# Small vectors as three packed arrays, identity and token tiles loaded first, constants and compression weights later, in a two-block transformer kernel

**Trace summary.** The page is one execution under the profiler, slowest core; times in us unless marked ns, Lnnn a source line. Parts: engine busy times, 40 slices in busy tenths (PEclk is TensorE's granted clock), DMA queues, the critical chain, the costliest instruction groups (busy, mean ns, idle before and its releaser), DMA issues.

```text
span 986.8 us, 11334 instructions
## 1 busy us (share of the span) xinstructions
PE 855.6 (87%) x4398; PEld 684.7 (69%) x4398; DVE 567.3 (57%) x875; ACT 455.3 (46%) x718; POOL 65.9 (7%) x115
## 2 busy tenths in 40 slices
PE   0999788799978877998999669999999999999991
PEld 0677686667768656996774468888877777777770
DVE  0183564318356447763332656444557888888885
ACT  2225454322545435463221225344446777777762
POOL 1213002021300200002110000000000000000000
PEclk9999897999989798998558779999999999999996
DMA  9365224326222241542010164255446998998941
GB/s 257 120 231 91 90 98 82 128 59 232 84 98 87 106 155 37 171 171 85 1 44 0 44 255 171 103 218 191 171 171 243 353 341 322 359 341 317 363 172 43
DMA packets 72964, 162.94 MB, mean 165 GB/s; under 512 B 28496, under 2 KB 40784, under 8 KB 68816
## 3 DMA queue, kind: packets, MB, share of 16 engines
q1 hardware_dynamic: 63440, 155.96, 44.9%
q10 hardware_dynamic: 9312, 5.74, 2.7%
q0 software_dynamic: 160, 0.52, 0.2%
HBM read 161.17 MB, written 1.05 MB: 164 GB/s over the span
## 4 chain that ended last, share of the span: by engine, by line
PE 81%; DVE 9%; ACT 5%; issue 2%; SPq 1%; DMA 1%; POOL 0%; ACTq 0%; DVEq 0%; POOLq 0%
PE bank L734 14%; PE bank L1085 12%; PE bank L1087 11%; PE bank L1086 11%; PE bank L757 4%; PE bank L758 4%; PE bank L759 4%; PE bank L789 3%; PE bank L773 2%; PE bank L774 2%; PE bank L775 2%; PE bank L1026 2%; PE bank L806 2%; DVE unit_low L1203 2%; PE bank L1066 2%
## 5 line engine op out<-in xcount | busy, mean ns | idle before, releaser
L1203 DVE TENSOR_TENSOR unit_low<-weight_ring,unit_high 128x1024 fp32r<-128x1024 f32 x256 | 310.2, 1225 | 151.6 <-ACT unit_high L1677 148.7
L1677 ACT ACTIVATE unit_high<-weight_ring 128x1024 fp32r<-128x1024 f32 x256 | 269.1, 1064 | 178.6 <-PE bank L1087 121.4
L1085 PE MATMUL bank<-unit_high,sorted_high 128*128 128x512 f32 x320 | 129.6, 405 | 5.4 <-DVE unit_low L1203 5.3
L1086 PE MATMUL bank<-unit_low,sorted_high 128*128 128x512 f32 x320 | 126.9, 397 | 0.0
L1087 PE MATMUL bank<-unit_high,sorted_low 128*128 128x512 f32 x320 | 126.8, 396 | 0.0
L757 PE MATMUL bank<-tokens_high,unit_high 128*128 128x256 f32 x320 | 93.2, 291 | 5.8 <-DVE unit_low L1203 5.8
L734 PE MATMUL bank<-weight_ring,normed_T 128*128 128x296 f32 (+4 forms) x320 | 94.3, 453 | 1.7 <-DVE normed_T L1199 1.7
L758 PE MATMUL bank<-tokens_low,unit_high 128*128 128x256 f32 x320 | 91.5, 286 | 0.0
L759 PE MATMUL bank<-tokens_high,unit_low 128*128 128x256 f32 x320 | 91.4, 286 | 0.0
L734 PEld LDWEIGHTS bank<-weight_ring,normed_T 128*128 128x128 f32 x320 | 60.2, 190 | 31.4 <-issue 15.9
L1085 PEld LDWEIGHTS bank<-unit_high,sorted_high 128*128 128x128 f32 x320 | 60.5, 189 | 24.6 <-issue 5.6
(11 more groups left out here) (255 smaller groups left out, 1179.0 us busy)
## 6 DMA issues: line engine op xcount, KB each, us to landing
weight_ring<-in_w_gate SPq DMA_DIRECT2D x16, 2048.0 KB, 7.7
weight_ring<-in_w_up SPq DMA_DIRECT2D x16, 2048.0 KB, 8.1
weight_ring<-in_w_down SPq DMA_DIRECT2D x16, 2048.0 KB, 8.1
weight_ring<-in_w_in SPq DMA_DIRECT2D x12, 2048.0 KB, 8.6
weight_ring<-in_w_out SPq DMA_DIRECT2D x6, 2048.0 KB, 7.9
weight_ring<-in_w_in SPq DMA_DIRECT2D x4, 1536.0 KB, 8.4
weight_ring<-in_w_in SPq DMA_DIRECT2D x4, 1024.0 KB, 7.4
weight_ring<-in_w_in SPq DMA_DIRECT2D x2, 1184.0 KB, 8.2
```

The source lines that it names most:

```text
L1085: pe.matmul(dst[:, :], t_hi, w_hi, start=first, stop=False)
L1086: pe.matmul(dst[:, :], t_hi, w_lo, start=False, stop=False)
L1203: return V.tensor_tensor(out_, whole, high.bitcast(F32), ALU.subtract)
L1677: return nc.scalar.activation(out_, in_, func, **kw)
```

**Timings so far.**

| | before |
|---|---|
| median of 3 runs | 991.34 us (989.31 to 993.34) |
| the profiled execution | 988.63 us |
| its span in the trace | 986.8 us |
| TensorE matmul busy | 855.6 us, 87% of the span |
| TensorE's share of the chain that ended last | 81% |
| VectorE, ScalarE, GpSimd busy | 567.3, 455.3, 65.9 us |
| mean granted TensorE clock | 0.914 of full speed |
| DMA | 162.94 MB in 72,964 packets, 28,496 of them under 512 B |

**Computes.**

```python
def rmsnorm(x, g):
    xf = x.astype(jnp.float32)
    y = xf * lax.rsqrt(jnp.mean(xf * xf, axis=-1, keepdims=True) + EPS)
    return (y * g.astype(jnp.float32)).astype(x.dtype)
...
    def compress(tok, w):
        blocks = tok[:, cmp_idx] + pe_cmp
        return blocks.reshape(B, n_cmp, CMP_LEN * HEAD_DIM) @ w
...
def _hybrid_mixer(h, w_in, b_in, conv_w, conv_b, a_log, d_skip, ssd_norm_g, w_out):
    bsz, s, _ = h.shape
    proj = jnp.einsum('bsd,de->bse', h, w_in) + b_in
    z, xbc, dt_raw, q, k, v, f_raw = _split_cols(proj, IN_SIZES)
    xbc = jax.nn.silu(_causal_dwconv(xbc, conv_w, conv_b))
...
def _hier_moe(h, rg_w, rg_b, re_w, re_b, w_gate, w_up, w_down):
...
    g_logits = (hf @ rg_w + rg_b).astype(jnp.float32)
...
    e_all = (jnp.einsum('td,gde->tge', hf, re_w) + re_b).astype(jnp.float32)
```

**Patch.** The 10 vector loads and the four pooling blocks of the first block become one array of 32 columns and one of ready-made pooling blocks, and the 21 vector loads of the second block become one of 382 columns; the host packs them by layout alone. Each has a semaphore of its own. The identity is loaded ahead of the other constants, whose load is issued after the first squares. Each token tile has a semaphore. Position rows and compression weights are split: the rows are issued after the inverse root, the weights after the first copy of the transposed tokens. Waits on constants and zeroed memory move behind the first transposes, and a one-column square root is issued ahead of the squares.

```diff
+        small = Region(sb("small_vectors", 792), 792)
...
-            for dst, src in pairs:
-                eng.dma_start(dst, src, allow_slow_non_contiguous=True).then_inc(small_loaded, 16)
-            eng.wait_ge(zeroed, ZEROED)
-            for dst, src in blocks_:
-                eng.dma_start(dst, src, allow_slow_non_contiguous=True).then_inc(small_loaded, 16)
...
-                sp.dma_start(x[:, tt, :], a["x"][0, tt * P:(tt + 1) * P, :]).then_inc(x_loaded, 16)
+                sp.dma_start(x[:, tt, :], a["x"][0, tt * P:(tt + 1) * P, :]).then_inc(x_loaded[tt], 16)
+            sp.dma_start(packed1_f, a["layer_vectors"][:, :]).then_inc(small_loaded, 16)
             for n, (s, job, pieces) in enumerate(loads):
-                if n == 1:
-                    load_layer_vectors(sp)
+                if n == SLOTS:
+                    sp.dma_start(pw[:, :, :, :].rearrange("p a b c -> p (a b c)"), a["pool_blocks"][:, :])\
+                        .then_inc(pool_w_loaded, 16)
                 if job is not None:
                     wait_filled(sp, job)
                 for dst, src in pieces:
                     sp.dma_start(dst, src).then_inc(slot_here[s], 16)
                 if n == 2 * SLOTS:
-                    load_second_vectors(sp)
+                    sp.dma_start(packed2_f, a["second_vectors"][:, :]).then_inc(small2_loaded, 16)
...
             def pool_product(l):
                 pe.wait_ge(pooled.sem, pooled.at(l, 1))
+                pe.wait_ge(pool_w_loaded, 16)
...
-            pe.wait_ge(const_loaded, 16)
-            pe.wait_ge(zeroed, ZEROED)
+            pe.wait_ge(ident_loaded, 16)
             for l in range(LAYERS):
...
-                pe.wait_ge(cmp_loaded, 64 * (l + 1))
+                pe.wait_ge(pe_loaded, 32 * (l + 1))
                 transposes((l, "peT"), [pe2[0:32, :, :].rearrange("p a b -> p (a b)")], rows=32)
...
                 pe.wait_ge(blocks.sem, blocks.at(l, 1))
+                pe.wait_ge(cmp_loaded, 32 * (l + 1))
                 ps = [claim((l, name)) for name in ("kcmp", "vcmp")]
...
-            dve.wait_ge(const_loaded, 16)
-            dve.wait_ge(small_loaded, SMALL)
-            dve.wait_ge(zeroed, ZEROED)
+            dve.wait_ge(small_loaded, 16)
             for l in range(LAYERS):
...
                 hT_split.fire(low_of(xg_lo[:, :, :], hT[:, :, :], xg_hi[:, :, :]))
+                dve.wait_ge(const_loaded, 16)
+                dve.wait_ge(zeroed, ZEROED)
...
-            act.dma_start(cst[:, :], a["shape_constants"][:, :]).then_inc(const_loaded, 16)
+            act.dma_start(cst[:, 0:P], a["shape_constants"][:, 0:P]).then_inc(ident_loaded, 16)
+
+            def load_positions(l):
+
+                for n in range(2):
+                    act.dma_start(pe2[0:32, n, :], a["pe_cmp"][l]).then_inc(pe_loaded, 16)
 
             def load_cmp(l):
 
                 for n, name in enumerate(("w_cmp_k", "w_cmp_v")):
-                    act.dma_start(pe2[0:32, n, :], a["pe_cmp"][l]).then_inc(cmp_loaded, 16)
                     act.dma_start(wcmp[n * HD:(n + 1) * HD, :, :], a[name][l].rearrange("(k d) e -> d k e", d=HD))\
                        .then_inc(cmp_loaded, 16)
...
                 if l == 0:
-                    act.wait_ge(x_loaded, 16 * TT)
+                    act.wait_ge(ident_loaded, 16)
+                    step(run(warm, ident[:, 0:1], ACT.Sqrt))
...
                 for tt in range(TT):
+                    if l == 0:
+                        act.wait_ge(x_loaded[tt], 16)
                     sumsq.fire(run(hn[:, tt, :], x[:, tt, :], ACT.Square, accum_out=stat[:, 0, tt:tt + 1]))
-                if l == 0:
-                    act.wait_ge(zeroed, ZEROED)
-                    load_cmp(0)
+                    if l == tt == 0:
+                        act.dma_start(cst[:, P:CONST_W], a["shape_constants"][:, P:CONST_W]).then_inc(const_loaded, 16)
                 act.wait_ge(invms.sem, l + 1)
                 rstd_s.fire(run(stat[:, 2, :], stat[:, 1, :], ACT.Sqrt))
                 if l == LAYERS:
                     break
+                if l == 0:
+                    act.wait_ge(zeroed, ZEROED)
+                    load_positions(0)
 
                 for tt in range(TT):
                     for hf in range(2):
                         wait_drained(act, (l, "hT", tt, hf))
                 hT_high.fire(run(xg_hi[:, :, :], hT[:, :, :]))
+                if l == 0:
+                    load_cmp(0)
...
-            zero_list = (blk, vcB, kcT, du, b16, pw[:, :, :, :], pe2, kcN, dtf[:, 7:8, 0:1])
+            zero_list = (blk, vcB, kcT, du, pe2, kcN, dtf[:, 7:8, 0:1])
```

More of the change, by code:

```diff
@@ L54 @@
 SLOT = KT * 512
-ZEROED = 9
+ZEROED = 7
 STREAM = [(0, 0), (1, 0), (0, 1), (2, 0), (1, 1), (0, 2), (2, 1), (1, 2), (0, 3), (1, 3), (2, 2), (2, 3)]
@@ L60 @@
 SORTED = P * sum(map(len, WINDOWS))
-SMALL = 16 * 14
-SMALL2 = 16 * 21
+LAYER_VECTORS, SECOND_VECTORS = 32, 382
 ARENA = 12584
@@ L374, in build @@
         ex = shaped(ex_f, 2, NH, T)
-        small = Region(sb("small_vectors", 790), 790)
+        small = Region(sb("small_vectors", 792), 792)
         stat = small.take(4, TT)
-        normw = small.take(LAYERS, KT)
+        packed1_f, packed2_f = small.take(LAYER_VECTORS), small.take(SECOND_VECTORS)
+        packed = Region(packed1_f, LAYER_VECTORS)
+        normw, cw, psc = packed.take(LAYERS, KT), packed.take(LAYERS, 3, 2), packed.take(LAYERS, 2)
+        packed = Region(packed2_f, SECOND_VECTORS)
+        wdtf, b_dtf, bx, bqk = packed.take(KT, 16), packed.take(2), packed.take(8), packed.take(8)
+        cw2, cb2, g8, dsk, wr, rb = (packed.take(*n) for n in ((4, 8), (8,), (KT,), (SH,), (KT, 20), (20,)))
         rt_f = sb("rope_scratch", 384)
@@ L384, in build @@
         gate = small.take(TT, 12)
[L385 to L388, removed]
+        a_neg, b16, warm = small.take(1), small.take(1), small.take(1)
         dA = small.take(4, 16)
[L390 to L396, removed]
         rl = small.take(TT, 20)
@@ L502, in at @@
                 return l * self.per + k
-        x_loaded, const_loaded, small_loaded, small2_loaded = (sem(n) for n in (
-            "x_loaded", "constants_loaded", "layer_vectors_loaded", "second_vectors_loaded"))
+        x_loaded = [sem(f"x{tt}_loaded") for tt in range(TT)]
+        const_loaded, ident_loaded, small_loaded, small2_loaded, pool_w_loaded, pe_loaded = (sem(n) for n in (
+            "constants_loaded", "identity_loaded", "layer_vectors_loaded", "second_vectors_loaded", "pool_weights_loaded",
+            "position_rows_loaded"))
         cmp_loaded, vec_loaded, brow_loaded, stored = (sem(n) for n in (
@@ L534, in build @@
         gathered_high, y_high, put_done = Signal("sorted_tokens_high_made"), Signal("expert_rows_high_made"), Signal("rows_put_back")
-        yz, g8_ones = Signal("y_gated"), Signal("merge_ones")
+        yz = Signal("y_gated")
         def row(name):
             return a[name].rearrange("(o n) -> o n", o=1)
[L540 to L548, removed]
-            for dst, src in pairs:
-                eng.dma_start(dst, src, allow_slow_non_contiguous=True).then_inc(small_loaded, 16)
-            eng.wait_ge(zeroed, ZEROED)
-            for dst, src in blocks_:
-                eng.dma_start(dst, src, allow_slow_non_contiguous=True).then_inc(small_loaded, 16)
-            assert SMALL == 16 * len(pairs + blocks_)
@@ L556, in load_second_vectors @@
[L556 to L575, removed]
@@ L953, in _ @@
                     wait_drained(pe, ("hT", tt, hf))
-            pe.wait_ge(small2_loaded, SMALL2)
+            pe.wait_ge(small2_loaded, 16)
+            pe.wait_ge(const_loaded, 16)
             ps = claim(("dtf",))
@@ L1389, in _ @@
             split_weights(UNITS)
-            dve.wait_ge(small2_loaded, SMALL2)
-            coef_in.fire(V.tensor_tensor(b16[0:16, 2:3], b16[0:16, 0:1], C("sgn", rows=16), ALU.mult))
+            dve.wait_ge(small2_loaded, 16)
+            coef_in.fire(V.tensor_tensor(b16[0:16, 0:1], b_dtf[0:16, 0:1], C("sgn", rows=16), ALU.mult))
             dve.wait_ge(dt_exp.sem, 2)
@@ L1404, in _ @@
             step(V.memset(R[2], 1.0))
-            step(V.tensor_scalar(R[3], R[4], b16[0:16, 3:4], -1.0, ALU.mult, ALU.mult))
+            step(V.tensor_scalar(R[3], R[4], a_neg[0:16, 0:1], -1.0, ALU.mult, ALU.mult))
             step_on(cum_ready, V.tensor_tensor_scan(R[5], R[2], R[3], 0.0, ALU.mult, ALU.add))
@@ L1462, in _ @@
                 yz.fire(V.tensor_tensor(merged[:, tt, 0:512], merged[:, tt, 0:512], z2[:, tt, :], ALU.mult))
-            dve.wait_ge(g8_ones.sem, 1)
             for tt in range(TT):
@@ L1850, in _ @@
                 if l + 1 < LAYERS:
+                    load_positions(l + 1)
                     load_cmp(l + 1)
@@ L1867, in _ @@
             split_weights(UNITS)
-            act.wait_ge(small2_loaded, SMALL2)
+            act.wait_ge(small2_loaded, 16)
+            act.wait_ge(const_loaded, 16)
             act.wait_ge(coef_in.sem, 1)
```

(35 more changed lines are left out.)

**Effect.** New time over old: 0.9837, so faster.

| | before | after |
|---|---|---|
| median of 4 runs | 992.34 us (989.31 to 993.45) | 975.64 us (974.76 to 976.73) |
| ratio, 95% interval | | 0.9837 (0.9811 to 0.9863) |
| the profiled execution, its span | 988.63 us, 986.8 us | 976.73 us, 974.9 us |
| mean granted TensorE clock of it | 0.914 | 0.913 |
| TensorE matmul busy | 855.6 us | 856.5 us |

A forecast was written before the change was run, and what follows sets the result against it. The prediction took TensorE as the bound, with 81% of the chain; the first transpose some 11 us sooner, less a part given back to the position rows, left 8 us: 991.3 - 8 = 983 us, range 979 to 988.

The forecast's parts named there:

- the wait for the last pooling block is what the change removes: At the head, VectorE waits until 21.18 us for the last pooling block, keeping TensorE idle until 22.79 us; the change removes this.
- the later issue of the position rows: At the head, rows issued only after the root, at about 10.5 to 12 us; projections start 8 us sooner instead of 11.
- the tokens land at about 8 us as before, perhaps a little sooner, and the first transpose begins at 11 to 12.5 us: At the head, the start hangs on tokens and norm; the first transpose comes some 11 us sooner than 22.79 us.
- The steps of the norm in between: Between tokens and first transpose: two squares take 2.1 us, and end of VectorE's wait to first transpose is 1.6 us.
- the position rows come at 17 to 19 us, and the projections start 8 us sooner: Rows take 6.7 us to land; their transpose on TensorE falls from 26.12 us to 17.5 to 19.5, ahead of the projections.
- nothing else should stop TensorE: After the projections start, first weights land by about 12 us, the next are issued some 12 us sooner; no further stop.
- The step from first projection to end: From the projections' start to the kernel's end: the 8 us gained should reach the end, 991.3 - 8 = 983 us.
- the compression weights land near 27 us and used near 39: After the head, the moved compression weights land near 27 us, before their use near 39, so TensorE is not stopped.
- the 21 transfers of the second block wait for nobody that matters: Second block's 21 removed issues: no gain from them, as no DMA stands in the chain between 60 and 135 us.
- The clock as the way to the other side: Over 855.6 us of matmuls, a mean grant 0.015 below 0.914 would cost 14 us, ending at about 997 us.

**Why the prediction was wrong in size.**

The forecast was 983 us, 8 us faster, from a range of 979 to 988. The change brought twice that: 975.64 us, against 992.34 before, and 11.9 us of it show in the two traces. The direction was right, and so was the place: the first 30 us, where TensorE had nothing to do. What failed in the size is the head: the tokens, and behind them the position rows, were forecast too late, so that the projections were to start 8 us sooner and started 13.6 us sooner.

**The main cause of the gain.** The small vectors' wait was not the only one. TensorE had two waits standing one behind the other at the head: VectorE's for the last of 14 small transfers, until 21.2 us, and TensorE's own for the compression weights, whose second half was issued at 11.8 us and took 8.7 us to land, so was there at about 20.5 us. Its issue in the timeline of the kernel before, and its row among the DMA issues:

```profile
11.80 0.61 ACTq L1685 DMA_DIRECT2D probs<-in_w_cmp_v  x1
```

```profile
probs<-in_w_cmp_v ACTq DMA_DIRECT2D x1, 512.0 KB, 8.7
```

The gain comes from taking both away at once. The two sides, measured: with the first block's vectors packed and nothing else the kernel took 992.39 us (ratio 1.0014, nothing gained); the changed kernel with only the position rows and compression weights put back to their old place took 992.19 us against 992.13 of the kernel before (ratio 1.0009, everything lost), its first projection starting at 27.85 us instead of 13.55. Packing plus the later issue of these weights, with tokens and constants as before, took 984.82 us (0.9933); the new order with the 14 transfers left in place took 986.46 us (0.9951).

**Forecast: the wait for the last pooling block is what the change removes.** True but half of it. The prediction took the later issue of the position rows for a price, of 3 us. Together with the later weights it is what makes the rest count. Left where they were, the compression weights meet the ring loads that SyncE now issues 9 us sooner: TensorE's wait for them ended at 26.73 us with the packing alone, 6 us later than the 20.5 us worked out for before. The prediction was not hurt in its sum by this, since it forecast the whole change, but its account of what carries the gain was wrong.

**Forecast: the tokens land at about 8 us as before, perhaps a little sooner, and the first transpose begins at 11 to 12.5 us.** The first failed term. The first square started at 5.08 us and the first transpose at 8.91, 2.1 to 3.6 us sooner than forecast. The steps of the norm in between were right. The prediction kept the old landing time, though the change moves 899 KB of constants out of that stretch: the two tiles landed 3.9 and 4.8 us after their issue, against 5.9 and 7.0 before. It also left out that a semaphore for each tile lets ScalarE begin on the first, where it had waited for the second until 8.2 us. With the constants issued at 1.2 us again the first square still started at 4.92 us, but the second moved to 7.46 and the first transpose to 10.26, so the late constants are worth 1.35 us of this. The packing has no share in it: with the 14 transfers back in their place the first square started at 4.99 us.

**Forecast: the position rows come at 17 to 19 us, and the projections start 8 us sooner.** The second failed term, and where the first one arrives. The rows were issued at 7.8 to 8.6 us, not 10.5 to 12, and landed at 13.09 us, after 4.9 us and not 6.7. TensorE waited 0.57 us for them instead of the 2 to 4 us forecast. The projections started 13.6 us sooner, not 8. The 6.7 us were the mean of 5.2 and 8.2, and the 8.2 belong to the row that was issued behind half of the compression weights on the same queue, which the change takes from in front of it. The DMA engines were not idle in its place: from 8 to 13 us they were busy throughout and moved 399 GB/s, against 251 before.

**Forecast: nothing else should stop TensorE.** Nothing stopped it, but something slowed it. Until about 17 us the matmuls of the projections took 701 ns instead of 412. The instructions that read the weight ring, in the changed kernel, from 13.5 to 15.3 us and from 18 to 23 us (ns min/median/max):

```profile
L695 PE MATMUL bank<-weight_ring,normed_T x4: 701/701/832, 13.6 to 15.2; 128*128 128x296 f32 x4
```

```profile
L695 PE MATMUL bank<-weight_ring,normed_T x21: 412/412/413, 17.8 to 22.8; 128*128 128x296 f32 x21
```

That took 1.7 us of the 13.6, and 11.9 reached the end of the span. The step from first projection to end was right: the difference at the drain of the index projections (45.74 against 33.83 us) is the difference at the end. The prediction had the compression weights land near 27 us and used near 39. The second half landed at 28.4 us, and the first matmul on them came at 63.3 us, so this reading was wrong and cost nothing.

**Forecast: the 21 transfers of the second block wait for nobody that matters.** Right: packed alone they gave a ratio of 0.9996 (0.9983 to 1.001).

**The clock as the way to the other side.** The mean did not fall. The granted clock of the changed kernel was 0.913 to 0.915 in all four runs.

**What the profiles don't account for.** They show 11.9 us, the medians 16.7. The profiled execution of before (988.63 us) was faster than any of the 33 other runs of that kernel timed beside the experiments (988.74 to 994.42 us, median 991.09), and the profiled one of the changed kernel the slowest of its four. Of those 33 runs 18 had a mean granted clock of 0.914 or 0.915 and a median of 989.9 us, and 15 one of 0.908 to 0.911 and a median of 993.1. So about 3 us hang on which clock an execution got. Whether the changed kernel gets the lower clock less often can't be said from four runs; with the constants at the start one run of four had 0.908 and took 980.12 us. Against the 18 runs at its own clock the change is worth 989.9 - 975.6 = 14.3 us, of which the traces show 11.9. The last 2.4 us are what the two profiled executions lie off the medians at their clock, 1.3 us below and 1.1 us above; they are the spread between single executions, and no trace shows where in the program they lie.

**What to carry to other kernels.**

When a wait is to be removed, look for the one that ends next behind it on the same path, and ask what the freed queue will now send into the first transfers. Here packing 14 transfers into two was worth nothing until the megabyte of weights that nobody reads before 60 us was moved behind the transfers that everybody waited for. And a landing time belongs to the stretch and to the place in the queue where it was read: look at each transfer and not at the median, and ask what stood ahead of it and what the change leaves there.

**What the runs showed of the hardware.**

**The issue of a transfer can hold its engine for microseconds.** A position row of 8 KB that was issued ahead of the compression weights took 0.34 to 0.45 us to issue, even from 7.79 us on in the changed kernel, in a stretch where the DMA engines moved 399 GB/s. The issue right behind the first half of the compression weights took long in every kernel, whatever it was: with an 8 KB row 2.39 us before, 5.96 us with the first block's vectors packed alone, and 7.00 us in the changed kernel with the weights at their old place, with two ring loads in flight and the third still being issued on SyncE's queue; with the second half of the weights 2.14 to 5.02 us. The changed kernel has such a hold too:

```profile
14.16 5.02 ACTq L1651 DMA_DIRECT2D probs<-in_w_cmp_v  x1
```

Everything in ScalarE's program behind it waits, which was the root of the norm in the kernel with the weights at their old place, and is nothing urgent in the changed one. The second half of the weights took 14.2 us to land in the changed kernel, no less than the 13.4 us at its old place. The change made it no faster; it put it where nobody waits. What the hold depends on, the runs do not separate.

The Trainium skill, page "DMA: Bandwidth & Descriptors", section "Issuing engines are not separate DMA queues", says that transfers started by different engines end up on the same 16 DMA engines and interleave. The traces fit that: the second half of the compression weights took 8.7 us to land before, and 11.4 us with the first block's vectors packed alone, where SyncE issued its next ring loads 9 us sooner. The same section calls the time that the sequencer spends on an issue "usually small relative to the DMA itself"; the 7.00 us of the row's 17.2 us to landing are a case where that did not hold, and the measurement decides.

**TensorE's first projections ran slow in some executions and not in others, and the clock row did not show it.** The changed kernel's row of the stretches (us, PE, PEld, DVE, ACT, POOL busy, granted clock, DMA share, GB/s), and the matmuls of the kernel with the constants at the start between 8 and 31 us:

```profile
15.00:16.00 1.00, 1.00 (x3) 0.68 (x3) 0.65 (x1) 0.32 (x1) 0.00 (x0) 1.00 1.07 375
```

```profile
L695 PE MATMUL bank<-weight_ring,normed_T x58: 412/413/488, 14.7 to 30.8; 128*128 128x296 f32 x32, 128*128 128x384 f32 x26
```

The same matmul took 701 ns in the one and 412 ns in the other. In the changed kernel TensorE had been idle until 8.91 us, worked 3.65 us, paused 0.57 us and went on at the slow pace until about 17 us. With the constants at the start it was idle until 10.26 us, worked 3.45 us, paused 0.53 us and went on at full pace from 14.70 us. With longer pauses, of 4.75 us (vectors packed alone) and 7.97 us (weights at the old place), the projections began slow too: the 64 matmuls took 20.07 and 20.18 us instead of 18.55. The 1.00 in the row is no measurement there. The trace's record of the granted clock begins at 17.0 us in the changed kernel, at 13.4 with the constants at the start, and at 30.2 and 31.2 in the two kernels with the longer pauses, each time with the full clock, and a stretch ahead of the first entry is shown as 1.00. In the changed kernel 17.0 us is where the matmuls step from 701 to 412 ns.

The Trainium skill, page "TensorE: Matmul & The Clock Gate", part "The HAM clock gate", tells that the array's clock starts from its idle state at 1.2 GHz, rises to 2.4 GHz after activity, and that the place of the step differs from run to run. The traces agree with a slow start and a step to full speed after work. That the slow level is 1.2 GHz they do not show by themselves, as 701 ns is 1.7 times 412 and not twice it. The steps at 17.0 and 13.4 us are those of two kernels, 8.1 and 3.1 us after TensorE's first transpose; no run here shows one kernel stepping at two places. The price of the slow start was 1.5 to 1.7 us.
